# Summing the squares of x on the tensor engine, tile by tile, in a two-layer hybrid decoder step

## The chip, the cores and the metric

One NeuronCore of a Trainium2 chip runs the whole program as one launch. The metric is the device time of one execution in microseconds (us). The engines are called as in the profile: PE (TensorE matmuls), PEld (TensorE weight loads), DVE (VectorE), ACT (ScalarE), POOL (GpSimd), SP (SyncE, which issues most of the DMAs).

## The reference, cut to what matters

Two layers, each with four blocks that start with an RMSNorm of the running activation and end with an RMSNorm of the block's output:

```python
def rmsnorm(x, g):
    xf = x.astype(jnp.float32)
    y = xf * lax.rsqrt(jnp.mean(xf * xf, axis=-1, keepdims=True) + EPS)
    return (y * g.astype(jnp.float32)).astype(x.dtype)
...
    h = x + 0.5 * rmsnorm(swiglu(rmsnorm(x, n_f1_pre), w_f1_gate, w_f1_up, w_f1_down), n_f1_post)
    u = rmsnorm(h, n_mix_pre)
    proj = u @ w_in
...
    h = h + rmsnorm(mix, n_mix_post)
    h = h + 0.5 * rmsnorm(swiglu(rmsnorm(h, n_f2_pre), w_f2_gate, w_f2_up, w_f2_down), n_f2_post)
    gate = jax.nn.sigmoid(rmsnorm(h, n_ple_pre) @ w_ple_gate)
    h = h + rmsnorm((p_emb.astype(h.dtype) @ w_ple_proj) * gate, n_ple_post)
```

The model width is 1024, there are 256 prompt tokens and 64 sample tokens (320 in all), the FFN width is 2816. What the change touches is the mean of squares inside the norm at the start of each block ("the norm of x"): 4 per layer, 8 in all. The norms at the end of a block ("the norm of y") are computed in a similar way and stay as they are.

## The kernel before

Activations are kept transposed: x is 8 tiles (KT) of 128 model columns by 320 tokens, in fp32. One pass over the 8 tiles feeds each block's first products; the norm's factor is applied after the product, so the products can start before the sum of squares is known. The blocks are numbered stage 0 (first FFN), 1 (mixer), 2 (second FFN) and 3 (the gate of the per-layer embeddings). Each engine has its own instruction stream, written out by hand, and waits on semaphores named by stage and tile (wait_of).

At the start of a stage:
- DVE updates x tile by tile (norm_out, L1125 to L1137), and where the stage's products are split, it also makes u_lo, the low part of the scaled tile (rest_of_u, L1118).
- ACT, in make_u (L811), scales tile j into u_hi (u in stage 1), then writes the square of tile j into one of 4 slots of sq. From tile 4 on it must wait until the slot is free, here until POOL has added the older square (L819). Further work can be put between the tiles: in stage 0 of layer 0 the splits of the first weight tiles, in stage 3 evictions and splits.
- POOL, in add_squares (L681), adds the squares of tiles 0 to 6 into sumsq, six additions in a row.
- PE runs the products. In stages 0 and 2 (ffn, L1608) the first two pairs of gate and up tiles are done k by k: for each of the 8 tiles of u, 12 matmuls (2 tiles, gate and up, 3 split terms each, L1595 to L1597). Then pair 2 follows; in its middle stand the two calls of mean (L1562): 3 matmuls with sumsq as stationary operand and 3 with the eighth square, each 128x128 stationary by one column of the constant 1/1024, which leave the mean of squares of each token in a column of PSUM. Stage 3 has the same form (L2043 to L2061), stage 1 does 4 fp32 matmuls for each tile (L1753 to L1762) and the mean after the pass.
- Behind the mean: ACT takes the root (root_of), DVE the reciprocal (column_of), PE spreads it over the partitions (spread_of_r, L1575), ACT keeps it as r_pre (keep_r_pre), and only then go on the evictions of the first tiles.

Weights come through a ring of 4 slots of 1 MB; SP issues the loads in a fixed order. Each tile is split into a high part by ACT (split_hi) and a low part by DVE (split_lo), three tiles ahead. For layer 0, stage 0 DVE's order is L1209 to L1215: u_lo of tiles 0 to 3, split_lo of weight tile 0, u_lo of tiles 4 to 7, split_lo of tiles 1 and 2; PE starts its first pass when weight tiles 0 and 1 are both split (L1615).

In stage 1 PE needs, right behind its pass and the mean, p_tok, the embeddings of the tokens, which it transposes (L1766 to L1771). SP issues that load (L609, L611) behind the loads of the mixer's first weights and behind 16 reads of the page table into registers (L601); it waits for the end of the first FFN (L608), not for the pass of stage 1.

Of the kernel before, what the change touches and what calls it, by code (L numbers as in the profile page):

```python
# [269 lines left out]
def build(nc, A, O, totals):  # L270
# [25 lines left out]
    with ctx:  # L296
# [55 lines left out]
        sq = place("sq", [P, 4 * T + P - TS])  # L352
# [119 lines left out]
        x_ready = sig("x_ready")  # L472
        ms_ready, root_ready, r_col_ready, r_spread = (
# [37 lines left out]
        def sq_tile(j, a=0, b=T):  # L511
            return sq[:, j % 4 * T + a:j % 4 * T + b]
# [158 lines left out]
        def _(pool):  # L671
# [4 lines left out]
            pool.memset(sq[:, 4 * T:], 0.0).then_inc(*once(pads_ready))  # L676
# [4 lines left out]
            def add_squares(L, side, stage):  # L681

                for j in range(1, ADDS + 1):
                    wait_of(pool, square_ready, L, side, stage, j)
                    if j > 1:
                        wait_of(pool, square_added, L, side, stage, j - 1)
                    first = sq[:, 0:T] if j == 1 else sumsq[:, 0:T]
                    pool.tensor_tensor(sumsq[:, 0:T], first, sq[:, j % 4 * T:j % 4 * T + T], ALU.add  # L688
                                       ).then_inc(*named(square_added, L, side, stage, j))
# [29 lines left out]
            for L in counts.layers():  # L719
                add_squares(L, "x", 0)  # L720
# [3 lines left out]
                add_squares(L, "x", 1)  # L724
# [69 lines left out]
                add_squares(L, "x", 2)  # L794
                hidden_rest(L, 2)
                add_squares(L, "y", 2)
                add_squares(L, "x", 3)
# [5 lines left out]
        def _(act):  # L803
# [7 lines left out]
            def make_u(L, stage, norm, between=None):  # L811

                dst = u if stage == 1 else u_hi
                for j in range(KT):
                    wait_of(act, x_ready, *x_before(L, stage, j))
                    act.activation(dst[:, j, :], x[:, j, :], ACT.Copy, scale=gains[:, norm, L, j:j + 1]
                                   ).then_inc(*named(u_ready, L, stage, j))
                    if j >= 4:
                        wait_of(act, square_added, L, "x", stage, sums_before(j))  # L819
                    act.activation(sq_tile(j), x[:, j, :], ACT.Square  # L820
                                   ).then_inc(*named(square_ready, L, "x", stage, j))
                    for todo in (between or {}).get(j, ()):
                        todo()
# [83 lines left out]
            for L in counts.layers():  # L907
                first = (L, "gateup1", 0)
                if L == 0:
                    act.wait_ge(pads_ready.sem, 5)  # L910
                    make_u(L, 0, 0, {3: [lambda: split_hi(first)], 7: [lambda: split_hi(ahead(first, 1)),
                                                                       lambda: split_hi(ahead(first, 2))]})
# [156 lines left out]
        def _(dve):  # L1069
# [135 lines left out]
            for L in counts.layers():  # L1205

                if L == 0:
# [3 lines left out]
                    split_lo(first)  # L1211
                    for j in range(4, KT):
                        rest_of_u(L, 0, 0, j)
                    split_lo(ahead(first, 1))
# [330 lines left out]
        def _(pe):  # L1545
# [28 lines left out]

            def spread_of_r(L, side, stage):  # L1575
# [32 lines left out]
            def ffn(L, which, stage):  # L1608
# [10 lines left out]
                for k in range(KT):  # L1619
                    wait_of(pe, u_lo_ready, L, stage, k)  # L1620
                    for n in range(2):
                        half_of(n, 0, first=k, end=k + 1)
                        half_of(n, 1, first=k, end=k + 1,
                                last=named(tile_done, L, f"gateup{which}", n) if k == KT - 1 else None)
                for n in range(2, FT):
# [3 lines left out]
                    if n == 2:  # L1629
                        half_of(n, 0, end=KT // 2)  # L1630
                        mean(L, "x", stage, 0)
                        mean(L, "x", stage, 1)
# [109 lines left out]
            for L in counts.layers():  # L1742
# [20 lines left out]
                mean(L, "x", 1, 0)  # L1763
                mean(L, "x", 1, 1)
# [278 lines left out]
                for c in range(KT):  # L2043
                    wait_of(pe, u_lo_ready, L, 3, c)
                    for j in range(4):
                        gate(j, first=c, end=c + 1, last=named(tile_done, L, "ple_tile", j) if c == KT - 1 else None)
                        if c == KT - 1 and j % 2:
                            same(tile_done, L, "ple", j // 2)
                for j in range(4, KT):
# [6 lines left out]
                    if j == 4:  # L2056
                        gate(j, end=KT // 2)
                        mean(L, "x", 3, 0)
                        mean(L, "x", 3, 1)
# [56 lines left out]
```

## Time and profile before

| | us |
|---|---|
| median of 3 runs | 1739.24 |
| lowest and highest | 1734.85, 1739.85 |
| the profiled execution | 1740.34 |
| span of its trace | 1738.2 |
| PE busy in the span | 1608.2 (93%) |
| POOL busy | 507.4 (29%) |

The span is the profiled stretch on the core, the rest of the execution's time lies around it. A line of the profile names the source line, engine, operation and tiles. PE counts as busy from a matmul's start to its modelled end, so overlapping matmuls each have a duration longer than the distance at which they follow one another. The chain of waits is the chain of work that ended last, followed back from the end: each piece has a start, a length and what ran; a piece of a matmul there is the time until the next one, and its count has matmuls and weight loads together. PEclk is the granted clock of TensorE as a share of 2.4 GHz: 1.00 or 0.50.

### The profile page before, as it was taken

What the parts mean: (1) busy time and instruction counts of PE and PEld (TensorE: products, weight loads), DVE (VectorE), ACT (ScalarE), POOL (GpSimd) and SP (SyncE); (2) the same over time, 40 slices, a digit from 0 to 9 for tenths busy, and PEclk for the clock granted to TensorE, in tenths of its full rate; (3) what the DMA queues carried; (4) which work ended last, traced back from release to release, by engine and by line L of the source; (5) the groups of instructions that cost most, each with busy time, mean ns of one, the idle gap of its engine ahead of it and who ended that gap; (6) DMA issues with size and microseconds to landing.
All of it is one profiled execution on the core that took longest, in us unless ns stands there. A gap on an engine that the chain in (4) does not pass through costs nothing.

```text
span 1738.2 us, 23711 instructions
## 1 busy us (share of the span) xinstructions
PE 1608.2 (93%) x9796; PEld 1459.4 (84%) x9796; DVE 897.0 (52%) x1303; ACT 583.4 (34%) x792; POOL 507.4 (29%) x395
## 2 busy tenths in 40 slices
PE   5999998998888899999789999989979879999996
PEld 4999996666747899999779999856767579999996
DVE  3755432347645576534656553322684547654454
ACT  3433232221225433334543333312211534333452
POOL 2554211212311265410226441111142024553011
PEclk9999998999878899999989999999997689999997
DMA  6655463462024355455325545454501254555530
GB/s 173 165 151 138 133 157 76 126 146 73 25 57 119 105 143 155 134 161 177 97 74 146 146 123 151 116 136 98 154 25 31 73 146 106 153 154 143 150 120 31
DMA packets 375791, 207.98 MB, mean 120 GB/s; under 512 B 50426, under 2 KB 372900, under 8 KB 375556
## 3 DMA queue, kind: packets, MB, share of 16 engines
q1 hardware_dynamic: 373732, 199.13, 42.3%
q0 software_dynamic: 1664, 5.54, 1.1%
q8 instruction: 77, 1.26, 0.3%
q10 hardware_dynamic: 288, 1.81, 0.3%
q14 instruction: 30, 0.25, 0.0%
HBM read 199.60 MB, written 6.85 MB: 119 GB/s over the span
## 4 chain that ended last, share of the span: by engine, by line
PE 86%; DVE 8%; ACT 3%; DMA 2%; issue 1%; POOL 1%; SPq 0%; POOLq 0%; DVEq 0%
PE ps L1595 20%; PE ps L1596 20%; PE ps L1597 20%; PE ps L1586 12%; DVE slot_lo L1115 2%; PE ps L1757 2%; PE ps L1894 1%; PE ps L1854 1%; PE ps L1570 1%; PE ps L1579 1%; ACT slot_hi L830 1%; PE ps L1735 1%; PE ps L1929 1%; PE ps L1911 1%; DMA p_tok<-in_p_sample 1%
## 5 line engine op out<-in xcount | busy, mean ns | idle before, releaser
L1595 PE MATMUL ps<-u_hi,slot_hi 128*128 128x320 f32 x1536 | 485.5, 316 | 27.7 <-DVE slot_lo L1115 19.6
L1596 PE MATMUL ps<-u_lo,slot_hi 128*128 128x320 f32 x1536 | 478.5, 312 | 0.0
L1597 PE MATMUL ps<-u_hi,slot_lo 128*128 128x320 f32 x1536 | 477.4, 311 | 0.0
L1115 DVE TENSOR_TENSOR slot_lo<-slot,slot_hi 128x2048 fp32r<-128x2048 f32 (+1 forms) x164 | 334.5, 2040 | 233.6 <-ACT slot_hi L830 233.5
L830 ACT ACTIVATE slot_hi<-slot 128x2048 fp32r<-128x2048 f32 (+1 forms) x164 | 279.9, 1707 | 393.5 <-DMA slot<-in_w_f_up 271.6
L1595 PEld LDWEIGHTS ps<-u_hi,slot_hi 128*128 128x128 f32 x1536 | 293.0, 191 | 29.9 <-issue 19.5
L697 POOL TENSOR_TENSOR hidden_tmp<-gate_out,up_out 128x320 f32<-128x320 f32 x88 | 226.5, 2573 | 295.6 <-ACT gate_out L894 295.3
L1597 PEld LDWEIGHTS ps<-u_hi,slot_lo 128*128 128x128 f32 x1536 | 293.1, 191 | 0.0
L1596 PEld LDWEIGHTS ps<-u_lo,slot_hi 128*128 128x128 f32 x1536 | 292.9, 191 | 0.0
L1596 PE MATMUL ps<-hidden_lo,slot_hi 128*128 128x320 f32 x704 | 217.8, 309 | 0.0
L1597 PE MATMUL ps<-hidden_hi,slot_lo 128*128 128x320 f32 x704 | 217.8, 309 | 0.0
L1595 PE MATMUL ps<-hidden_hi,slot_hi 128*128 128x320 f32 x704 | 217.3, 309 | 0.0
L1148 DVE TENSOR_TENSOR gate_in<-ps,r_pre 128x320 f32<-128x320 f32 x88 | 43.1, 490 | 206.7 <-PE ps L1597 196.7
L688 POOL TENSOR_TENSOR sumsq<-sumsq,sq 128x320 f32<-128x320 f32 x80 | 79.0, 987 | 240.3 <-ACT sq L852 195.8
L1586 PE MATMUL ps<-u,slot 128*128 128x320 f32 x512 | 147.9, 450 | 0.0
L1586 PEld LDWEIGHTS ps<-u,slot 128*128 128x128 f32 x512 | 100.4, 198 | 42.8 <-issue 6.1
L1595 PEld LDWEIGHTS ps<-hidden_hi,slot_hi 128*128 128x128 f32 x704 | 132.4, 188 | 0.0
L1596 PEld LDWEIGHTS ps<-hidden_lo,slot_hi 128*128 128x128 f32 x704 | 132.2, 188 | 0.0
L1597 PEld LDWEIGHTS ps<-hidden_hi,slot_lo 128*128 128x128 f32 x704 | 132.0, 188 | 0.0
L688 POOL TENSOR_TENSOR sumsq<-sq 128x320 f32<-128x320 f32 x16 | 20.6, 1288 | 306.9 <-ACT sq L852 177.8
L1155 DVE TENSOR_TENSOR hidden_hi<-gate_out,up_out 128x320 fp32r<-128x320 f32 x88 | 102.7, 1167 | 0.0
L700 POOL TENSOR_TENSOR hidden_lo<-hidden_tmp,hidden_hi 128x320 fp32r<-128x320 f32 x88 | 77.1, 876 | 37.6 <-DVE hidden_hi L1155 37.6
(284 smaller groups left out, 1853.6 us busy)
## 6 DMA issues: line engine op xcount, KB each, us to landing
slot<-in_w_f_gate SPq DMA_DIRECT2D x88, 512.0 KB, 4.0
slot<-in_w_f_up SPq DMA_DIRECT2D x88, 512.0 KB, 5.3
slot<-in_w_f_down SPq DMA_DIRECT2D x64, 704.0 KB, 4.6
slot<-in_w_in SPq DMA_DIRECT2D x16, 1024.0 KB, 5.2
slot<-in_w_in SPq DMA_DIRECT2D x32, 256.0 KB, 4.3
slot<-in_w_ple_gate SPq DMA_DIRECT2D x8, 1024.0 KB, 5.2
state<-in_state_hgrn SPq DMA_DIRECT2D x8, 512.0 KB, 6.1
slot<-in_w_out SPq DMA_DIRECT2D x16, 256.0 KB, 4.4
```

The source lines that it names most:

```text
L688: pool.tensor_tensor(sumsq[:, 0:T], first, sq[:, j % 4 * T:j % 4 * T + T], ALU.add).then_inc(*named(square_added, L, side, stage, j))
L697: ch.add(pool.tensor_tensor(hidden_tmp[:, h, :], gate_out[:, h, :], up_out[:, h, :], ALU.mult))
L700: pool.tensor_tensor(hidden_lo[:, n, :], hidden_tmp[:, h, :], hidden_hi[:, n, :].bitcast(F32), ALU.subtract).then_inc(*named(hidden_ready, ...
L830: act.activation(hi_of(name), slots[SLOT_OF[name]][:, 0:size_of(name)], ACT.Copy).then_inc(*named(hi_ready, *name))
L1115: dve.tensor_tensor(lo_of(name), slots[SLOT_OF[name]][:, 0:size_of(name)], hi_of(name).bitcast(F32), ALU.subtract).then_inc(*named(lo_read ...
L1148: dve.tensor_tensor(gate_in[:, h, :], ps[:, bank, 0:T], r_pre[:, :], ALU.mult).then_inc(*named(gate_scaled, L, which, n))
L1155: dve.tensor_tensor(hidden_hi[:, n, :], gate_out[:, h, :], up_out[:, h, :], ALU.mult).then_inc(*named(hidden_hi_ready, L, which, n))
L1586: ins = pe.matmul(bank, weights(k), rhs[k], start=(k == 0), stop=(k == n - 1))
L1595: pe.matmul(bank, hi(k), rhs_hi[k], start=(k == 0), stop=False)
L1596: pe.matmul(bank, hi(k), rhs_lo[k], start=False, stop=False)
L1597: ins = pe.matmul(bank, lo(k), rhs_hi[k], start=False, stop=(k == n - 1))
L1757: ins = pe.matmul(ps[:, MIX_BANK[2 * i + k], 0:T], s[:, c, 128 * k:128 * k + 128], u[:, c, :], start=(c == 0), stop=(c == KT - 1))
```

## The change

In each pass PE now takes every square as it comes: after the matmuls of tile k stand three matmuls with square k as stationary operand and one column of 1/1024, accumulated over all 8 tiles in the token columns (add_square). Square 7 goes where the mean stood. For the norm of x POOL adds nothing any more. A slot of sq is free when PE has used it (square_used), so ACT's square of tile j waits for PE's tile j - 4. Each slot of sq gets its own zeroed pad. In layer 0, stage 0 the split of weight tile 1 is moved ahead of tiles 4 to 7 on ACT and on DVE, because PE must be past its first tile before ACT can go on with square 4.

```diff
-        sq = place("sq", [P, 4 * T + P - TS])
+        sq = place("sq", [P, 4 * (T + P - TS)])
...
         def sq_tile(j, a=0, b=T):
-            return sq[:, j % 4 * T + a:j % 4 * T + b]
+            at = j % 4 * (T + P - TS)
+            return sq[:, at + a:at + b]
...
-            pool.memset(sq[:, 4 * T:], 0.0).then_inc(*once(pads_ready))
+            pool.memset(sq[:, :], 0.0).then_inc(*once(pads_ready))
...
             for L in counts.layers():
-                add_squares(L, "x", 0)
                 hidden_rest(L, 1)
                 add_squares(L, "y", 0)
                 pool.wait_ge(late_in.sem, 16)
-                add_squares(L, "x", 1)
...
                 add_squares(L, "y", 1)
-                add_squares(L, "x", 2)
                 hidden_rest(L, 2)
                 add_squares(L, "y", 2)
-                add_squares(L, "x", 3)
                 add_squares(L, "y", 3)
...
                     if j >= 4:
-                        wait_of(act, square_added, L, "x", stage, sums_before(j))
+                        wait_of(act, square_used, L, stage, j - 4)
                     act.activation(sq_tile(j), x[:, j, :], ACT.Square
                                    ).then_inc(*named(square_ready, L, "x", stage, j))
...
-                    make_u(L, 0, 0, {3: [lambda: split_hi(first)], 7: [lambda: split_hi(ahead(first, 1)),
-                                                                       lambda: split_hi(ahead(first, 2))]})
+                    make_u(L, 0, 0, {3: [lambda: split_hi(first), lambda: split_hi(ahead(first, 1))],
+                                   7: [lambda: split_hi(ahead(first, 2))]})
                     act.dma_start(late_table[:, :], A["late"]).then_inc(*dma(late_in))
...
                     split_lo(first)
+                    split_lo(ahead(first, 1))
                     for j in range(4, KT):
                         rest_of_u(L, 0, 0, j)
-                    split_lo(ahead(first, 1))
                     split_lo(ahead(first, 2))
...
+            def add_square(L, stage, k):
+
+                wait_of(pe, square_ready, L, "x", stage, k)
+                for t in range(3):
+                    ins = pe.matmul(ps[:, 7, T + t:T + t + 1], sq_tile(k, t * P, t * P + P), mean_model[:, 0:1],
+                                    start=(k == 0 and t == 0), stop=(k == KT - 1), skip_group_check=True)
+                ins.then_inc(*(named(ms_ready, L, "x", stage) if k == KT - 1 else named(square_used, L, stage, k)))
...
                         half_of(n, 1, first=k, end=k + 1,
                                 last=named(tile_done, L, f"gateup{which}", n) if k == KT - 1 else None)
+                    if k < KT - 1:
+                        add_square(L, stage, k)
...
                     if n == 2:
                         half_of(n, 0, end=KT // 2)
-                        mean(L, "x", stage, 0)
-                        mean(L, "x", stage, 1)
+                        add_square(L, stage, KT - 1)
                         half_of(n, 0, first=KT // 2)
                         spread_of_r(L, "x", stage)
...
                             if k == 1:
                                 same(tile_done, L, kind, i)
-                mean(L, "x", 1, 0)
-                mean(L, "x", 1, 1)
+                    add_square(L, 1, c)
...
                         if c == KT - 1 and j % 2:
                             same(tile_done, L, "ple", j // 2)
+                    if c < KT - 1:
+                        add_square(L, 3, c)
...
                     if j == 4:
                         gate(j, end=KT // 2)
-                        mean(L, "x", 3, 0)
-                        mean(L, "x", 3, 1)
+                        add_square(L, 3, KT - 1)
                         gate(j, first=KT // 2, last=named(tile_done, L, "ple_tile", j))
                         spread_of_r(L, "x", 3)
```

## Rows read from the trace of the kernel before

**Rows 1.** Page, the chain that ended last: share of the span by engine.

```profile
PE 86%; DVE 8%; ACT 3%; DMA 2%; issue 1%; POOL 1%; SPq 0%; POOLq 0%; DVEq 0%
```

**Rows 2.** Waits of PE: line waited for, us in total, times, longest us.

```profile
PE ps L1595 <- DVE slot_lo L1115: 19.6, 7, 10.7
...
PE ps L1770 <- DMA p_tok<-in_p_sample: 8.0, 2, 4.2
```

**Rows 3.** L688, POOL's additions: ns min/median/max, starts; who waited (us, times).

```profile
L688 POOL TENSOR_TENSOR sumsq<-sumsq,sq x80: 859/882/2725, 15.4 to 1717.3; 128x320 f32<-128x320 f32 x80
...
  PE ps L1570: 13.2, 2
```

**Rows 4.** Chain of waits at 871 us, layer 0's last norm of y.

```profile
873.05 2.74 PE ps L1570 x12
```

**Rows 5.** Stretches, layer 0's passes of stages 0, 2, 3 (times, busy us, PEclk, DMA).

```profile
27.70:45.80 18.10, 18.10 (x110) 18.10 (x110) 1.92 (x1) 0.00 (x0) 0.00 (x0) 1.00 0.07 21
...
580.20:599.70 19.50, 19.50 (x121) 19.50 (x121) 11.99 (x20) 5.85 (x13) 6.04 (x6) 0.87 0.13 39
828.00:845.00 17.00, 17.00 (x122) 17.00 (x120) 11.46 (x15) 8.38 (x14) 4.52 (x5) 1.00 0.16 44
```

**Rows 6.** Chain of waits around one half of a mean, layer 0's third norm of y.

```profile
818.95 0.56 PE ps L1570 x6
819.51 0.25 PE ps L1595
819.76 0.15 PE ps L1596
```

**Rows 7.** Chain of waits around a whole mean, layer 0's third norm of x.

```profile
598.55 1.23 PE ps L1570 x12
599.79 0.26 PE ps L1595
```

**Rows 8.** Chain of waits behind layer 0's pass of stage 1.

```profile
290.19 5.22 DMA p_tok<-in_p_sample
...
295.45 1.90 PE ps L1770 x6
297.36 1.47 PE ps L1579 x6
```

**Rows 9.** Stretches there: us, PE, PEld, DVE, ACT, POOL busy, PEclk, DMA share, GB/s.

```profile
291.30:295.10 3.80, 0.00 (x0) 0.00 (x0) 0.17 (x1) 0.26 (x1) 0.00 (x0) 1.00 1.17 311
295.50:302.00 6.50, 6.50 (x18) 4.36 (x19) 1.69 (x4) 1.83 (x4) 0.00 (x0) 0.50 0.51 106
```

**Rows 10.** SP's queue at the same place: start, us, line, issue.

```profile
287.55 2.03 SPq L557 DMA_DIRECT2D slot<-in_w_in  x4
289.63 0.52 SPq L609 DMA_DIRECT2D p_tok<-in_p_prompt  x1
```

**Rows 11.** L601, SP's reads of the page table: ns min/median/max, starts.

```profile
L601 SPq TENSOR_LOAD <-in_page_table_ptr x32: 815/819/1586, 259.5 to 1138.9; - x32
```

**Rows 12.** DVE at the start of the program, in order of time.

```profile
19.81 2.94 DVE L1115 TENSOR_TENSOR slot_lo<-slot,slot_hi 128x2048 fp32r<-128x2048 f32 x1
22.68 2.54 DVE L1121 SCALAR_TENSOR_TENSOR u_lo<-x,gains,u_hi 128x320 fp32r<-128x320 f32 x4
25.14 4.48 DVE L1115 TENSOR_TENSOR slot_lo<-slot,slot_hi 128x2048 fp32r<-128x2048 f32 x2
```

**Rows 13.** ACT at the start of the program, in order of time.

```profile
15.77 1.90 ACT L830 ACTIVATE slot_hi<-slot 128x2048 fp32r<-128x2048 f32 x1
17.57 0.55 ACT L816 ACTIVATE u_hi<-x,gains 128x320 fp32r<-128x320 f32 x1
18.02 0.46 ACT L820 ACTIVATE sq<-x 128x320 f32<-128x320 f32 x1
...
20.82 3.70 ACT L830 ACTIVATE slot_hi<-slot 128x2048 fp32r<-128x2048 f32 x2
```

**Rows 14.** POOL's memset of a 768-column tile.

```profile
0.75 0.74 POOL L674 MEMSET kv_tok<- 128x768 f32 x1 [0.29 <-POOLq L2112]
```

More of the change, by code:

```diff
@@ L472, in build @@
         x_ready = sig("x_ready")
+        square_used = sig("square_used")
         ms_ready, root_ready, r_col_ready, r_spread = (
@@ L686, in add_squares @@
                         wait_of(pool, square_added, L, side, stage, j - 1)
-                    first = sq[:, 0:T] if j == 1 else sumsq[:, 0:T]
-                    pool.tensor_tensor(sumsq[:, 0:T], first, sq[:, j % 4 * T:j % 4 * T + T], ALU.add
+                    first = sq_tile(0) if j == 1 else sumsq[:, 0:T]
+                    pool.tensor_tensor(sumsq[:, 0:T], first, sq_tile(j), ALU.add
                                        ).then_inc(*named(square_added, L, side, stage, j))
```

## The prediction

> **What bounds the kernel now.** I read the chain that ended last first: 86% of the span lies on PE and 1% on POOL [rows 1]. So the question is not what POOL is spared, but what PE is given to do. Next the waits of PE and the row of the additions that go [rows 2, 3]. PE waited for POOL's sums only twice (13.2 us), and both times were at a norm of y, in stage 3, which the change leaves as it is; the first of them ends at 873 us [rows 4]. For a norm of x PE never waited for POOL. Then the stretches of the passes in which the squares are made: from the first matmul to behind the mean PE is busy without a gap, 18.1 of 18.1, 19.5 of 19.5 and 17.0 of 17.0 us [rows 5], and the same three in layer 1. What is put into these passes lengthens them. Last, the two places where PE does stand idle and the change touches what lies before: the start of the program (10.7 us until slot_lo, the longest of its line) and p_tok in stage 1 (8.0 us in two waits, 4.2 and 3.8) [rows 2].
>
> **What is removed.** POOL loses 6 additions in each of 8 norms, 48 of 96, at a median of 0.88 us [rows 3], some 42 us of busy time. As no PE wait hangs on them, this is worth nothing by itself; POOL's later work (the rests of the hidden tiles) waits for other engines. The longer memset (1536 columns instead of 64) costs POOL under 1.5 us by the 768 columns in 0.74 us [rows 14], ahead of ACT's first tile: ACT is at its first weight split at 15.77 us [rows 13]. I cost both at 0.
>
> **What PE gets.** Per norm it did 6 one-column matmuls in one place; now it does 8 triples, 7 of them between the tiles of the pass. The price of one triple is on record: half a mean takes 0.56 us on the chain between two runs of split matmuls, and the first matmul behind it then 0.25 instead of 0.15 us [rows 6], so 0.56 + 0.25 - 0.15 = 0.66 us. A whole mean of six costs 1.23 + 0.26 - 0.15 = 1.34 us [rows 7], twice that, so the price grows with the number. Per pass: 8 x 0.66 - 1.34 = 3.94 us more. For stages 0, 2 and 3 of two layers that is **6 x 3.94 = 23.6 us**, all of it exposed, as those passes have no gap. A triple that falls into the slow start of a pass costs twice as much (six took 2.74 us there [rows 4]), but the slow stretch then holds fewer of the long matmuls, so if the clock rises at the same moment the sum stands. Bounds: 0.56 a triple, if the slower matmul behind it is an artefact (6 x (8 x 0.56 - 1.34) = 18.8), and 0.70 with a little for the semaphore (25.6).
>
> The page "TensorE: Matmul & The Clock Gate" of the Trainium skill says, under LDWEIGHTS (loading the stationary operand), that a weight load takes its columns divided by 1.2 ns, 107 ns for 128, and under Step-by-step that it runs under the matmul before it. By that a triple would be an estimated 0.32 us, the six passes 6 x (8 x 0.32 - 1.34) = 7.3 us instead of 23.6. The rows above show twice the price, and I go by them; what the mechanism would do here is a rival below.
>
> **Stage 1.** Here PE ends its pass and the mean at about 291.3 us, idles, and p_tok lands at 295.4 [rows 8, 9]. Does the landing move when the pass grows? SP issues p_tok at 289.63, right behind the mixer's loads [rows 10], and those stand behind 16 page-table reads a layer, which start at 259.5 us [rows 11], 30 us earlier. So p_tok hangs on the FFN's end and on SP's own queue, not on this pass. The pass grows by 7 triples and the mean shrinks by one, at 1.23/2 = 0.62 us in a stream that is fp32 anyway: 8 x 0.62 - 1.23 = 3.7 us, just inside the idle 4.2 and 3.8 us. Cost 0, at most 0.2 if a triple is 0.66.
>
> And something is gained: in the idle stretch nothing runs on PE, and behind it the granted clock is 0.50 (1.2 GHz) from 295.5 to 302.0, 6.5 us in which PE is busy throughout [rows 9] with the transposes, the spreading (1.90 and 1.47 us [rows 8]) and the first key tiles. With the squares in the gap the idle time is under 0.5 us; the clock should stay at 2.4 GHz, and the same work take about half: 3.2 us less per layer, **-6.5 us** in all. Bounds: 0 if the clock falls all the same, or if what follows is then late for another reason. SP's next mixer loads are the candidate, but PE needs them only after the transposes of the pages.
>
> **The start of layer 0.** DVE's second slot_lo is moved ahead of four u_lo, which hold it for 25.14 - 22.68 = 2.46 us, and the first slot_lo took 2.94 us beside POOL's additions, the later two 2.24 each [rows 12]. Without additions PE starts its first pass 2.46 + 0.70 = 3.16, say **3.1 us** earlier. This needs ACT's split of weight tile 1 by then: it moves to 17.6 us behind the first split, ends at 19.5, and is wanted at 22.1 [rows 12, 13]. If its data were later than that (they were there at 20.82, when it ran before), 0.6 us of the gain goes.
>
> **The new waits.** ACT's square of tile j now waits for PE's triple j - 4. Behind it on ACT stand u_hi of the next tiles, the splits between the tiles of stages 0 and 3, the load of the late table and the root. The chain from a freed slot is square 0.46, u_hi 0.55 [rows 13], u_lo 0.64 (2.54 for four [rows 12]), 1.65 us and some latencies, and it frees tile j + 1 while PE still has four tiles of 12 x 0.15 = 1.8 us [rows 6] to do before it wants it. So PE is covered by some 5 us; if that cover were gone, u_lo would be late next, up to 1.65 us per tile for three tiles. In layer 0 the split of weight tile 2 now stands behind square 7, and so behind PE's triple 3: about 24.5 + 4 x (1.8 + 0.66) = 34.3 us plus square, split 1.9 and slot_lo 2.2 is 39, where the pass ends at 44 at the earliest, and a slow clock moves both. I cost it at 0, like the late table, wanted only after the first FFN. PE in turn waits for the square of each tile, which ACT ends 0.46 us behind its u_hi, while PE does 12 matmuls first: 0.
>
> **Sum.** 23.6 - 6.5 - 3.1 = +14.0 us on the profiled 1740.3 (span 1738.2 and 2.1 around it). That execution lies 1.1 us above the median of the runs, 1739.2; against the median I forecast 1753.2.
>
> **Rivals.**
> - The clock falls in stage 1 all the same, or the earlier PE then waits for something else. For it: the clock stayed at 0.50 through the transposes and the spreading, although PE was busy [rows 9], so work of small matmuls does not always raise it. Against: what stood before its fall is an idle stretch, and that is gone. Time: 14.0 + 6.5 = +20.5, 1760.
> - The clock rises later in the four passes that start slow (stages 0 and 2), since a triple of small matmuls stands in the slow stretch. In the pass at 580 us PEclk is 0.87 over 19.5 us [rows 5], so some 2 x 0.13 x 19.5 = 5.1 us are slow; behind p_tok it was 6.5 [rows 9]. Price: with 6.5 us a pass loses (6.5 - 5.1)/2 = 0.7 us, and I allow twice that, 1.4: four passes give +5.6, 1758.8.
> - The other side, **not slower**: the weight loads of the squares run under the long matmuls around them. Place: each of the 48 triples; price: three matmuls at the distance of the split ones, 3 x 0.15 = 0.45 us [rows 6], as these load 128x128 weights too. Six passes then cost 6 x (8 x 0.45 - 1.34) = 13.6 us, and the sum is +4.0, 1743.2, no change. It decides from a triple of about 0.48 us downward, where the sum falls below 5.2 us; for a gain of that size a triple would have to cost 0.26. Against it: the triple in the same surroundings cost 0.66 [rows 6]. It is the rule of the Trainium skill cited above, at work in this kernel.
> - POOL's silence speeds DVE so much that PE profits elsewhere. For it: the 2.94 against 2.24 us [rows 12]. Against: no gap in the passes. It would give at most a few us, and I put it with the one above.
>
> **How the numbers follow.** The likeliest case, as summed, has 62%; the clock falling in stage 1 15%, the later rise 10%, not slower 10% (a third of it an actual gain), covers failing on ACT 3%. Low end: a triple at 0.56 gives 1748, and the runs of before lie 5 us apart, so the median of a few may be off by some 3: 1745. High end: the first rival at 1760 with a triple at 0.70 (+2.0): 1762. About 0.3%, 5.2 us, is what a measurement of this kernel tells from no change; above it on the slow side I put 0.87, within it 0.09 (two thirds of the not-slower case and a little of the likeliest), faster 0.04.
>
> **What would show it.** Right: in stages 0, 2 and 3 each triple takes about 0.56 us on the chain, with a first split matmul of 0.25 behind it; the stretch from the first matmul to behind the last triple is 3.9 us longer, PE without gaps; PE's first split matmul at about 24.5 us; PE's wait for p_tok below 0.5 us, and PEclk 1.00 behind it; POOL some 42 us less busy. Wrong: triples of 0.45 us or less, PE waits for u_lo or for a square inside a pass, p_tok landing later relative to the FFN's end, or PEclk 0.50 behind p_tok.

## The result, and the profile after

| | before | after |
|---|---|---|
| median, us | 1739.55 | 1760.68 |
| lowest and highest of 4 runs each | 1734.85, 1741.91 | 1759.64, 1763.94 |
| the profiled execution | 1740.34 | 1763.94 |
| span of its trace | 1738.2 | 1761.8 |

The ratio is 1.0128, 95% interval 1.0103 to 1.0153: slower by 1.3%. POOL's busy time fell from 507.4 to 461.6 us, PE's rose from 1608.2 to 1637.6. The profiled execution after lies 3.3 us above its median, so the traces are 23.6 us apart and the medians 21.1; what follows accounts for the traces. The chain that ended last, from the page of the kernel after (share of the span by engine):

```profile
PE 82%; DVE 8%; SPq 4%; ACT 3%; DMA 2%; issue 2%; POOL 1%; POOLq 0%; DVEq 0%
```

PE still ends last, POOL is at 1% as before [rows 1]. New is SPq with 4%, most of it the page-table reads (L603) ahead of p_tok. PE's waits of the kernel after (line waited for, us in total, times, longest us):

```profile
PE ps L1601 <- DVE slot_lo L1113: 15.9, 7, 7.0
PE ps L1568 <- POOL sumsq L690: 14.7, 2, 12.3
...
PE ps L1776 <- DMA p_tok<-in_p_sample: 3.9, 2, 2.6
```

The first wait for slot_lo is 3.7 us shorter than in [rows 2]. POOL is still waited for twice, at norms of y. p_tok is still waited for, 2.6 and 1.3 us.

**The triple.** The line of the triples (L1577) by itself in the kernel after: ns min/median/max, starts; and what PE waited for ahead of it:

```profile
L1577 PEld LDWEIGHTS ps<-early_table,sq x384: 187/192/337, 27.0 to 1723.2; 128*128 128x128 f32 x192
L1577 PE MATMUL ps<-early_table,sq x384: 164/250/353, 27.3 to 1723.2; 128*128 128x1 f32 x192
...
  ACT sq L818: 0.2, 1
```

PE has 384 matmul records and 384 weight loads on this line, and the program issues 192 matmuls there (8 norms, 8 tiles, 3 each). So each of these fp32 matmuls runs as two, each with a weight load of its own, while a split matmul has one record. The chain of waits in layer 0's pass of stage 3, at full clock (start, length, what; x6 are the six matmuls of one triple, as the chain counts matmuls alone, without the weight loads, also in the rows of the kernel before):

```profile
838.04 0.56 PE ps L1577 x6
838.60 0.26 PE ps L1601
...
840.48 0.56 PE ps L1577 x6
841.04 0.25 PE ps L1601
```

PE waited for a square once, for 0.2 us. A triple takes 0.56 us and the matmul behind it 0.25, as read off [rows 6]. Inside it one matmul starts 0.11 us after the other, so six come to 0.67 us, the same price. The same chain in layer 1's pass of stage 0, where the granted clock is 0.50:

```profile
896.45 1.07 PE ps L1577 x6
897.52 0.48 PE ps L1601
898.00 0.27 PE ps L1602
```

Here 1.07 + 0.48 - 0.27 = 1.28 us, and the six start 0.21 us apart. Stretches of the kernel after (us, busy of PE, PEld, DVE, ACT, POOL, PEclk, DMA share, GB/s): the start of layer 0's stage 2, of layer 1's stage 0, then the two places of p_tok:

```profile
582.90:591.30 8.40, 8.40 (x34) 8.40 (x35) 7.82 (x17) 3.74 (x8) 0.00 (x0) 0.50 0.01 2
892.95:905.30 12.35, 12.35 (x50) 12.35 (x50) 8.38 (x18) 4.67 (x10) 0.00 (x0) 0.50 0.00 1
...
295.20:297.70 2.50, 0.00 (x0) 0.00 (x0) 0.18 (x1) 0.21 (x1) 0.00 (x0) 1.00 0.91 191
297.80:304.50 6.70, 6.70 (x19) 4.55 (x20) 1.69 (x4) 1.83 (x4) 0.00 (x0) 0.50 0.51 116
...
1168.20:1169.30 1.10, 0.00 (x0) 0.00 (x0) 0.18 (x1) 0.22 (x1) 0.00 (x0) 1.00 0.65 140
1171.50:1175.00 3.50, 3.50 (x8) 2.16 (x7) 1.69 (x4) 1.77 (x4) 0.00 (x0) 0.51 0.48 108
```

The same two starts of passes in the kernel before:

```profile
580.18:585.30 5.12, 5.12 (x19) 5.12 (x20) 5.01 (x9) 2.74 (x7) 3.04 (x3) 0.50 0.00 0
880.63:885.70 5.07, 5.07 (x19) 5.07 (x20) 4.96 (x9) 2.70 (x7) 2.99 (x3) 0.50 0.02 5
```

PE is busy throughout in all four; the slow stretch grew from 5.1 to 8.4 and 12.4 us. In stage 1 there is still an idle stretch ahead of p_tok, and the clock is 0.50 behind it, in layer 1 from 2.1 us behind the first transpose. The chain of waits in layer 0 there, after:

```profile
290.91 0.72 SPq L611
291.67 6.01 DMA p_tok<-in_p_sample
297.73 1.90 PE ps L1776 x6
299.63 1.47 PE ps L1585 x6
```

Against [rows 8, 10], SP issues p_tok's first part 1.28 us later and the second lands 2.3 us later, while the pass ended 3.85 us later. The trace shows where SP lost the time: one load of the mixer's weights ahead of the page-table reads took 2.13 us to issue (at 257.65) instead of 0.92 (at 257.54), and the 16 reads took 28.0 us in both kernels; the load of p_tok's second part then took 6.01 us to land instead of 5.22. DVE's start, one line of before and two of after, in order of time:

```profile
17.35 2.54 DVE L1121 SCALAR_TENSOR_TENSOR u_lo<-x,gains,u_hi 128x320 fp32r<-128x320 f32 x4
```

```profile
17.37 1.93 DVE L1119 SCALAR_TENSOR_TENSOR u_lo<-x,gains,u_hi 128x320 fp32r<-128x320 f32 x4
19.21 4.49 DVE L1113 TENSOR_TENSOR slot_lo<-slot,slot_hi 128x2048 fp32r<-128x2048 f32 x2
```

The first four u_lo take 1.93 us instead of 2.54, and both slot_lo 4.49 together, where the first alone took 2.94 [rows 12]. PE's first split matmul starts at 23.92.

Where the time went, read as differences between the two traces at PE's landmarks (first matmul of a pass, end of the spreading, first transpose of the pages):

| part | predicted, us | measured, us |
|---|---|---|
| start, to PE's first split matmul | -3.1 | -3.7 |
| six passes of stages 0, 2, 3 | +23.6 | +28.3 |
| stage 1, from its pass to the pages, two layers | -6.5 | +2.6 |
| everything else | 0 | -3.6 |
| span | +14.0 | +23.6 |

The six passes one by one: layer 0 +3.8 (stage 0), +5.5 (stage 2), +4.1 (stage 3); layer 1 +7.4, +3.4, +4.1. Only those of stage 3, which never start slow, show the plain price.

### The profile page after: what moved, and what is told of

Same layout as the page of the kernel before. It is cut to its first block, busy times and chain, and to the rows that moved or that the text cites. A ratio compares the mean times of both kernels' runs of the same rounds, so it can differ in the third digit from the quotient of the medians.

```text
span 1761.8 us, 24198 instructions
## 1 busy us (share of the span) xinstructions
PE 1637.6 (93%) x10084; PEld 1490.0 (85%) x10084; DVE 881.5 (50%) x1303; ACT 583.6 (33%) x792; POOL 461.6 (26%) x347
## 4 chain that ended last, share of the span: by engine, by line
PE 82%; DVE 8%; SPq 4%; ACT 3%; DMA 2%; issue 2%; POOL 1%; POOLq 0%; DVEq 0%
PE ps L1601 20%; PE ps L1602 19%; PE ps L1603 19%; PE ps L1592 12%; SPq L603 3%; DVE slot_lo L1113 2%; PE ps L1577 2%; PE ps L1900 1%; ACT slot_hi L828 1%; PE ps L1742 1%; PE ps L1935 1%; PE ps L1860 1%; PE ps L1585 1%; DMA p_tok<-in_p_sample 1%; DMA slot<-in_w_f_up 1%
## 5 line engine op out<-in xcount | busy, mean ns | idle before, releaser
L1601 PE MATMUL ps<-u_hi,slot_hi 128*128 128x320 f32 x1536 | 488.1, 318 | 24.0 <-DVE slot_lo L1113 15.9
L690 POOL TENSOR_TENSOR sumsq<-sumsq,sq 128x320 f32<-128x320 f32 x40 | 39.8, 995 | 213.4 <-ACT sq L850 194.3
L690 POOL TENSOR_TENSOR sumsq<-sq 128x320 f32<-128x320 f32 x8 | 12.9, 1610 | 266.6 <-ACT sq L850 177.0
```

The lines of the kernel that those rows point to most:

```text
L690: pool.tensor_tensor(sumsq[:, 0:T], first, sq_tile(j), ALU.add).then_inc(*named(square_added, L, side, stage, j))
L1601: pe.matmul(bank, hi(k), rhs_hi[k], start=(k == 0), stop=False)
```

## The experiments

Each was timed against the kernel before on the same chip; its median there lay between 1739.0 and 1739.9. My theory after the result: a triple costs 0.68 us at full clock; in stages 0 and 2 the triples behind tiles 0 and 1 keep the clock at 0.50 for longer; in stage 1 nothing is gained as long as PE idles ahead of p_tok at all. The rivals: something else than the triples (the waits, DVE's or ACT's order) fills the passes; p_tok isn't what stage 1 waits for.

**1. Without, and with twice the triples.** In e1_no_triples, stages 0, 2 and 3 take only the triple of square 7: the squares of tiles 0 to 6 are left out of those means. In e2_triples_twice each triple there stands twice, the second into unused columns.

```diff
                         half_of(n, 1, first=k, end=k + 1,
-                                last=named(tile_done, L, f"gateup{which}", n) if k == KT - 1 else None)
-                    if k < KT - 1:
-                        add_square(L, stage, k)
+                                last=(named(tile_done, L, f"gateup{which}", n) if k == KT - 1 else
+                                      named(square_used, L, stage, k) if n == 1 else None))
```

(e1, and the same in stage 3; the slot of a square is freed by the last matmul of its tile.) And e2, behind the three matmuls of add_square:

```diff
+                if stage != 1:
+                    for t in range(3):
+                        ins = pe.matmul(ps[:, 7, T + 3 + t:T + 4 + t], sq_tile(k, t * P, t * P + P), mean_model[:, 0:1],
+                                        start=False, stop=(k == KT - 1), skip_group_check=True)
```

> The changed kernel, but in stages 0, 2 and 3 PE takes only the triple of square 7; the sums of squares of tiles 0 to 6 are left out there (stage 1 stays as changed), and a slot of sq is freed by the last matmul of each tile. Theory (the triples cost 0.66 us each on PE): 6 x 7 x 0.66 = 27.7 us below the changed kernel, 1733, and some us less still if the triples also keep the clock low; then it lies 4 to 10 us below the kernel before. Rival (the time lost is in waits of ACT or PE for slots and squares, not in the triples): no more than some 10 us below the changed kernel, above 1750.

> The changed kernel with each triple of stages 0, 2 and 3 done twice, the second into unused columns. Theory: 48 more triples at 0.62 to 0.68 us, plus 30 to 33 us, 1790 to 1794. Rival (their weight loads run under the long matmuls, 0.45 us a triple): plus 22 us or less, 1782. Second rival (the loss was the slow clock, which a second triple lengthens again): more than 38 us above the changed kernel.

Measured: 1727.62 us (0.9922, 0.9909 to 0.9936) and 1796.01 (1.0314, 1.0298 to 1.033). In stage 3 of layer 0, seven triples are 4.77 us (4.08 more than before with them, 0.69 less without): 0.68 each; the eight more of e2 are 5.39 us, 0.67 each. So the triples fill the passes, in stage 3 in proportion to their number; ACT's waits for a free slot, which e1 keeps, do not. Both totals missed what I expected by some us: e1 was lower, e2 higher. The misses point to the clock: in e2 the start of layer 0's stage 2 is slow for 15.3 us,

```profile
581.55:596.90 15.35, 15.35 (x64) 15.35 (x64) 8.48 (x18) 4.57 (x10) 0.00 (x0) 0.50 0.00 1
```

and in e1 for 3.5.

**2. The triples of tiles 0 and 1 later.** In stages 0 and 2 they stand behind tile 2, with the number of triples unchanged.

```diff
-                    if k < KT - 1:
-                        add_square(L, stage, k)
+                    for late in {2: (0, 1, 2), 3: (3,), 4: (4,), 5: (5,), 6: (6,)}.get(k, ()):
+                        add_square(L, stage, late)
```

> The changed kernel, but in stages 0 and 2 the triples of squares 0 and 1 stand behind tile 2, with that of square 2; their number is the same. Theory (a triple in the slow start of a pass keeps the clock at 1.2 GHz for longer): in the three passes of stages 0 and 2 behind a norm (580, 880 and 1433 us in the kernel before) the slow stretch is 3.5 to 5.6 us again, against 8.5, 12.4 and 3.8 in the changed kernel, and the time is 3 to 6 us below the changed kernel, 1755 to 1758. Rival (how long the clock stays low is chance, and the triples have no part in it): slow stretches of 8 to 12 us in one or two of the three passes again, and 1760 as before.

Measured: 1756.66 us (1.0101, 1.0086 to 1.0117), 4 us below the changed kernel's median, though the intervals overlap; so the stretches decide. They are, at the start of layer 0's stage 2 and layer 1's stage 0, then of stage 1 in layer 0, whose order was not touched, and of p_tok behind it:

```profile
577.95:583.00 5.05, 5.05 (x19) 5.05 (x20) 4.91 (x12) 2.71 (x6) 0.00 (x0) 0.50 0.00 0
886.45:890.20 3.75, 3.75 (x14) 3.75 (x15) 3.64 (x9) 2.18 (x6) 0.00 (x0) 0.50 0.01 2
270.40:279.30 8.90, 8.90 (x21) 6.15 (x22) 5.87 (x13) 4.40 (x10) 0.00 (x0) 0.50 0.00 0
297.35:303.00 5.65, 5.65 (x27) 4.05 (x28) 1.86 (x5) 2.10 (x5) 0.00 (x0) 1.00 0.49 112
```

8.4 and 12.4 us became 5.05 and 3.75, so these two starts are slow for longer when triples stand in the first tiles. In stage 1, the pass began slow for 8.9 us here against 2.8 in the changed kernel, though its order is the same, and grew so long that p_tok was there first; with no idle time ahead, the clock is 1.00 behind it.

The slow stretch of the passes, from the first matmul to where the granted clock rises, in all the runs (us; x0 is stage 0, and the number behind it the layer; stage 3 has none, and the first pass of the program stands below):

| kernel | x2, 0 | x0, 1 | x2, 1 | x1, 0 | x1, 1 |
|---|---|---|---|---|---|
| before | 5.2 | 5.1 | 5.1 | 3.8 | 3.4 |
| after | 8.4 | 12.4 | 3.9 | 2.8 | 3.9 |
| e1, no triples in x0, x2, x3 | 3.5 | 5.6 | 5.0 | 4.0 | 5.0 |
| e2, twice | 15.3 | 8.8 | 8.6 | 3.8 | 3.4 |
| e4, as after | 8.4 | 12.4 | 3.9 | 9.4 | 3.9 |
| e7, as after | 8.5 | 12.5 | 3.7 | 5.0 | 4.0 |
| e5, late in x0, x2 | 5.1 | 3.8 | 3.7 | 8.9 | 9.5 |
| e10, late in x0, x2 | 5.3 | 3.9 | 3.8 | 3.3 | 9.6 |
| e11, late in x1 too | 5.2 | 3.9 | 3.7 | 3.7 | 6.1 |

The first column and the second repeat in e4 and e7, so they are not chance from run to run. But in layer 1's stage 2 a triple in the first tiles changed nothing (3.9 and 3.7 with it, 3.7 to 5.1 without), unless it stood there twice; and in layer 1's stage 0 the double triples gave less than the single ones, 8.8 against 12.4. The four other kernels made from the one before (e3, e6, e8, e9) have 4.9 to 5.2 in the first three columns and 2.9 to 4.0 in the last two. The first pass of the program does not follow the theory. Its long matmuls start 0.27 us apart until the clock rises and 0.15 behind that; the clock's records begin with this rise, so [rows 5] show 1.00 for all of it. It is slow for 2.8 to 5.6 us without triples in its first tiles, 4.2, 3.6 and 8.1 with them (changed kernel, e4, e7), 3.2 with double ones, 2.9 to 5.7 with late ones.

**3. p_tok issued early, by ACT.** ACT issues p_tok's two loads ahead of the mixer, right behind the root of the first FFN's norm, instead of SP behind its queue; once in the kernel before (e3), once in the changed one (e4).

```diff
-                wait_of(sp, tile_done, L, "down1", 2 * KT - 1)
-                sp.dma_start(p_tok[:, 0:2, :], w("p_prompt", L).rearrange("l a (t p) d -> p (l a t) d", p=P)
-                             ).then_inc(*dma(embeddings_in))
-                sp.dma_start(p_tok[0:TS, 2, :], w("p_sample", L).rearrange("l b t d -> (l b t) d")
-                             ).then_inc(*dma(embeddings_in))
...
                 root_of(L, "y", 0)
+                act.dma_start(p_tok[:, 0:2, :], A["p_prompt"][L:L + 1].rearrange("l a (t p) d -> p (l a t) d", p=P)
+                              ).then_inc(*dma(embeddings_in))
+                act.dma_start(p_tok[0:TS, 2, :], A["p_sample"][L:L + 1].rearrange("l b t d -> (l b t) d")
+                              ).then_inc(*dma(embeddings_in))
```

> The kernel before, with p_tok issued by ACT behind the root of the first norm of y instead of by SP behind the page-table reads. Theory: PE's idle 8.0 us before p_tok go, and the clock stays at 2.4 GHz behind it (6.5 us): 8 to 14 us less, 1725 to 1731. Rival (what follows is bound by SP's later loads, so that the gain is given back at the key tiles or pages): 0 to 4 us less.

> The changed kernel with p_tok issued by ACT in the same way. Theory: with the cover of the p_tok wait gone the triples of stage 1 are exposed too; the distance to the kernel before with p_tok early is then 23.6 for six passes, 7.4 for two passes of stage 1 and 3.4 less at the start, +27.6 us, 1753 to 1759 in all. Rival (the passes lose to the clock and not to the triples): the distance is 20 us or less.

Measured: 1732.64 us (0.9956, 0.9942 to 0.997) and 1760.88 (1.012, 1.0105 to 1.0136), 28.2 apart. The wait for p_tok is gone from both, but in e3 another took its place, as the chain of waits shows:

```profile
288.93 5.37 DMA slot<-in_w_in
294.29 0.14 issue
294.43 8.61 PE ps L1585 x20
```

The key weights, issued at 288.93 behind the same page-table reads, are late next; in layer 0 PE waits 2.5 us and the clock is at 0.50 from 293.4. So p_tok was only the first of two things that hang on SP's queue. e4 gained nothing in time although its p_tok transposes ran at full clock: its pass of stage 1 in layer 0 started slow for 9.4 us.

**4. The page-table reads moved out of the way.** The 16 reads go behind the fourth weight tile of the first FFN, done once for both layers; in the kernel before (e6) and in the changed one (e7).

```diff
-                pages = [sp.value_load(A["page_table"][b:b + 1, n:n + 1], min_val=0, max_val=pool_pages - 1)
-                         for b in range(SEQS) for n in range(NPAGES)]
...
                 for n in range(FT):
                     gateup(L, 1, n)
+                    if L == 0 and n == 3:
+                        pages = [sp.value_load(A["page_table"][b:b + 1, n:n + 1], min_val=0, max_val=pool_pages - 1)
+                                 for b in range(SEQS) for n in range(NPAGES)]
```

> The kernel before with SP's 16 page-table reads done once, behind the fourth weight tile of the program, and kept for both layers, so that the mixer's loads and p_tok no longer stand behind them. Theory (what PE waits for behind the pass of stage 1 is SP's queue): no wait of PE for p_tok (8.0 us) nor for the key weights, PEclk 1.00 behind the pass: 10 to 16 us less, 1723 to 1729. Rival (another load is late next): 6 us less, as with p_tok alone.

> The changed kernel with the page-table reads moved in the same way. Theory: the triples of stage 1 are then exposed in full as well: 8 passes x 4.1 = 32.6, 3.7 less at the start and some 4 us for the slow clock: 32 to 34 us above the kernel before with the reads moved. Rival (stage 1 hides its triples also here): 24 us or less above it.

Measured: 1725.1 us (0.9916, 0.9903 to 0.993) and 1757.72 (1.011, 1.0095 to 1.0125), 32.6 apart. The chain of waits in e6:

```profile
290.54 1.23 PE ps L1571 x12
291.77 1.05 PE ps L1771 x6
292.82 0.81 PE ps L1580 x6
293.63 8.88 PE ps L1587 x32
```

and in e7:

```profile
294.50 0.56 PE ps L1578 x6
295.06 2.26 PE ps L1765 x8
297.32 0.56 PE ps L1578 x6
297.88 1.05 PE ps L1777 x6
...
299.75 8.88 PE ps L1593 x32
```

PE goes from the pass into the transposes without idling, the transposes take 1.05 instead of 1.90 us, the spreading 0.81 instead of 1.47 [rows 8], and the clock stays at 1.00:

```profile
291.65:297.65 6.00, 6.00 (x29) 4.25 (x29) 1.86 (x5) 2.10 (x5) 0.00 (x0) 1.00 0.40 112
```

This is worth 6.8 us in layer 0 and 6.9 in layer 1 (the shift of the first transpose of the pages against the kernel before). In the changed kernel it is worth 3.0 by the medians (the intervals overlap). By the traces stage 1 gains 8.0 us there against 14.3 in the kernel before, as its triples then stand where PE has no idle time to hide them, and 1.8 go back in the first pass with its slow start of 8.1 us. So 32.6 us is what the change costs where stage 1 hides none of it; the gain at the start, 3.5 us between these two traces, is already taken off.

The theory said that any idle time ahead of p_tok costs the gain. Other traces show that a very short one does not. In e2, PE idles for 0.54 us ahead of p_tok in layer 0, and the clock stays at 1.00:

```profile
300.60:306.60 6.00, 6.00 (x27) 4.30 (x28) 1.69 (x4) 1.83 (x4) 0.00 (x0) 1.00 0.53 110
```

There the stretch from the pass to the pages is 2.55 us shorter than in the kernel before. The clock stays at 1.00 also behind 0.11 us, in e1's layer 1. Behind 1.25 us (changed kernel, layer 1), 1.56 (e1, layer 0) and 1.67 (e2, layer 1) the clock is 0.50 for some 3.4 us, from 1.2 to 2.2 us behind the first transpose on; behind 2.6 us and more (changed kernel, layer 0; both layers of the kernel before and of e8) it is 0.50 for 6.8 us, from the first transpose or ahead of it.

**5. The order at the start alone.** The kernel before with only the new order of ACT and DVE at the start of layer 0; POOL's additions stay.

```diff
                     split_lo(first)
+                    split_lo(ahead(first, 1))
                     for j in range(4, KT):
                         rest_of_u(L, 0, 0, j)
-                    split_lo(ahead(first, 1))
```

(and on ACT split_hi of the same tile behind tile 3).

> The kernel before with only the other order at the start of layer 0 (weight tile 1 split ahead of tiles 4 to 7 of u on ACT and DVE); squares and sums as before. Theory: four u_lo are moved out of the way, 2.5 us, less what POOL's additions still cost the first slot_lo: PE starts its first pass at about 25 us and the time is 2 to 3.5 us less, 1736. Rival (the 3.7 us came from POOL's silence): PE starts at 27 us, no change.

Measured: 1736.29 us (0.9975, 0.9966 to 0.9984). DVE's start, and the additions on POOL beside it:

```profile
17.47 1.93 DVE L1121 SCALAR_TENSOR_TENSOR u_lo<-x,gains,u_hi 128x320 fp32r<-128x320 f32 x4
19.32 4.49 DVE L1115 TENSOR_TENSOR slot_lo<-slot,slot_hi 128x2048 fp32r<-128x2048 f32 x2
23.72 3.77 DVE L1121 SCALAR_TENSOR_TENSOR u_lo<-x,gains,u_hi 128x320 fp32r<-128x320 f32 x4
```

```profile
20.46 6.22 POOL L688 TENSOR_TENSOR sumsq<-sumsq,sq 128x320 f32<-128x320 f32 x3 [3.09 <-ACT sq L820]
```

PE starts at 24.02 against 23.92 in the changed kernel: the order alone gives the start its gain, the missing additions 0.1 us at most. With it the additions come later, at 20.46 instead of 18.56, so the first four u_lo are through before them. Beside them now are DVE's next four u_lo, 3.77 instead of 1.93 us, for which PE does not wait. The Trainium skill says on the page "SBUF — State Buffer", section Who interferes with whom, that a DVE instruction with two SBUF inputs contends with a GpSimd instruction that reads SBUF; the trace agrees (3.77 beside the additions, 1.93 without). Which of the two loses is not the same everywhere: the two slot_lo, also with two inputs and in part beside the additions, kept their 4.49 us, while the three additions took 6.22 us, against a median of 0.88 each [rows 3].

**6. What gains, put together.** The kernel before with the edits of 5 and of e6 (e9): neither needs the squares on PE.

> The kernel before with the two parts that gained when run alone: the new order at the start of layer 0 (2 to 3.5 us less) and the page-table reads moved ahead of the mixer's loads (14.5 us less). They lie 260 us apart and share no engine's queue at the same time, so if both causes are as I read them the gains add: 16.5 to 18 less than the kernel before, 1721 to 1723. If PE's start only moves a wait further on, as the last 0.9 us of the start did, the sum is smaller: 14 to 15 less, 1725.

Measured: 1723.79 us (0.9902, 0.9887 to 0.9917), 15.9 less, between what full and no addition of the gains would give. It is faster than the kernel before and the changed one. Its interval overlaps that of e6 alone; by the traces the start adds 2.0 us (span 1722.5 against 1724.5).

**7. The late triples again, without the wait for p_tok.** e7 with the edit of 2 (e10), and with triples 0 and 1 behind tile 2 in stage 1 as well (e11).

```diff
-                    add_square(L, 1, c)
+                    for late in {2: (0, 1, 2), 3: (3,), 4: (4,), 5: (5,), 6: (6,), 7: (7,)}.get(c, ()):
+                        add_square(L, 1, late)
```

> The changed kernel with the page-table reads moved ahead, and in stages 0 and 2 the triples of squares 0 and 1 behind tile 2. Theory (a triple in the slow stretch at the start of a pass makes that stretch longer): the same 4 us as for the changed kernel alone, against the kernel with the page reads moved, 1753 to 1755; stage 1's pass, whose triples stand as before, keeps its long slow stretch in layer 0 (8 us or more). Rival (the late triples gained by something else, as the order of the waits): another sum, and slow stretches that don't match.

> As the kernel beside it, but in stage 1 as well the triples of squares 0 and 1 stand behind tile 2. Theory: stage 1's slow stretch in layer 0 falls from 8 us or more to about 4, which is worth half the difference, about 2 us, and the time is 1751 to 1753. Rival: in stage 1 all matmuls are fp32 anyway, and what stretches the slow time there is something else, so that nothing changes, 1753 to 1755.

Measured: 1755.95 us (1.009, 1.0076 to 1.0103) and 1755.38 (1.0095, 1.0079 to 1.011). Against e7 that is 1.8 us less, not 4, with intervals that overlap, and the two do not differ from one another. The stretches at the starts of layer 0's stage 2, layer 1's stage 0, and stage 1 of both layers, in e10:

```profile
576.42:581.70 5.28, 5.28 (x20) 5.28 (x21) 5.14 (x12) 2.70 (x6) 0.00 (x0) 0.50 0.00 0
885.00:888.90 3.90, 3.90 (x15) 3.90 (x16) 3.79 (x9) 2.32 (x6) 0.00 (x0) 0.50 0.01 2
271.20:274.50 3.30, 3.30 (x7) 2.10 (x8) 3.19 (x8) 3.05 (x8) 0.00 (x0) 0.50 0.01 2
1131.95:1141.50 9.55, 9.55 (x22) 6.57 (x23) 5.90 (x13) 4.42 (x10) 0.00 (x0) 0.50 0.10 24
```

In these two passes the theory holds again (5.3, 3.9). In stage 1 my expectation fell: layer 0 started slow for 3.3 us, not over 8, and the long stretch, 9.6, came in layer 1, in the same order of instructions; it took back what the other passes had gained. In stage 1, 14 passes have this order: four are slow for 8.9 to 9.6 us, the others for 2.8 to 5.0; without triples ten passes have 2.9 to 4.0. Late triples there gave 3.7 and 6.1. So that a triple in the first tiles lengthens the slow start of stage 1 is suggested and not shown, and what decides between the short and the long one stays open.

## Why the prediction was right or wrong

The forecast was slower by 14.0 us, 1753.2. It came to 21.1 by the medians, 1760.7, inside the range of 1745 to 1762, and to 23.6 on the traces. By its steps:

- **POOL's additions are worth nothing: right.** 45.8 us of POOL's busy time went, PE's waits for POOL stayed at two, and e8 shows 0.1 us of the start for them. The longer memset (1.38 us) is not on the path.
- **The triple: right, a little small.** 0.66 us foreseen, 0.68 measured (e1, e2); a pass at full clock grew by 4.08, not 3.94. Six make 24.5 of the 28.3 us. The rival by which the weight loads are hidden (0.45) is out by e1 and e2. The prediction had the price from rows, but in this rival and in the estimate of 0.32 us it counted three matmuls and weight loads in a triple, and PE runs six. The Trainium skill's page "TensorE: Matmul & The Clock Gate" gives, under LDWEIGHTS, columns divided by 1.2 ns for a weight load, an estimated 107 ns for 128 columns and 0.64 us for six loads. The trace agrees at full clock, where the matmuls of a triple, each with its load, start 112 ns apart; at half clock it is 214 ns.
- **"If the clock rises at the same moment the sum stands": wrong.** The remaining +3.8 us of the passes (28.3 - 24.5) is a clock that rises later: +1.5 in layer 0's stage 2, +3.3 and -0.7 in layer 1's stages 0 and 2, -0.3 at the start of layer 0. The mechanism was a rival, at +5.6 for four passes; e5 and e10 confirm its place for layer 0's stage 2 and layer 1's stage 0, the triples of the first tiles. I had the price of about the right size, but as even over the passes; it is 0 or below in two and 3.3 us in one, and why is open.
- **Stage 1, the term of -6.5: wrong, and the step that failed.** It measured +2.6, 9.1 us of the 9.6 by which the sum missed. The pass grew as foreseen (3.73 us more in layer 0, 3.7 forecast). But the step "p_tok hangs on the FFN's end and on SP's own queue, not on this pass" took p_tok's landing as fixed: it came 2.3 us later in layer 0 and 1.4 later, from the start of the pass, in layer 1, so 2.6 and 1.3 us of idle time stayed, and the clock went to 0.50 behind both, in layer 1 for 3.5 us. The reason given for the gain is sound: with no idle time ahead the clock does stay at 1.00 (e5, e6, e7), and with 0.54 us too (e2). The margin was too thin: 4.2 and 3.8 us of idle time against 3.7 of new work left 0.5 and 0.1 to close by calculation, and a load behind SP's queue moves by more than that from one kernel to the next (in e2 it takes 5.35 us, in e1 6.26). In layer 0, 1.2 us of the delay lie in one slow issue ahead of the page-table reads and 0.8 in a longer load of p_tok itself; why these took longer stays open. And e3 shows a second late load behind the first one, which I had named as a bound and looked for in the wrong place (the weights after the pages, not those of the keys).
- **The start: right in size**, -3.7 for -3.1; the four u_lo ahead, faster by 0.6, are the rest. One of its reasons fell: the 0.70 us that I put down to the missing additions came in e8 with the additions in place. Of e8's 3.6 us at the start, 0.9 was lost again before the second FFN.
- **The new waits: right.** 0.2 us for a square, once; ACT's waits for PE's triples did not reach PE.
- **Not foreseen: -3.6 us elsewhere,** in stretches that the change doesn't touch. One of them is the end: from the last pass of stage 3 to the last spreading the granted clock is 0.88 after and 0.82 before, worth 1.2 us:

```profile
1725.90:1746.30 20.40, 15.14 (x91) 14.37 (x90) 10.10 (x18) 10.27 (x20) 6.85 (x6) 0.88 0.00 0
```

```profile
1701.10:1722.70 21.60, 16.34 (x90) 15.56 (x89) 9.79 (x18) 10.21 (x20) 6.83 (x6) 0.82 0.00 1
```

The first line is after, the second before. Another 1.9 us lie in layer 1's mixer. That the slow stretches fall on other work there is read from the traces; why they do was not tried.

So the right sign and price of the main term stand beside a gain that did not come. The other misses nearly cancel, by luck: +4.7 in the passes, -3.6 elsewhere, -0.6 at the start. The time that came is that of my first rival, 1760, and half of its mechanism: the clock did fall in stage 1, but with the idle stretch still there, not without it.

## What to carry to other kernels

Work moved from an idle engine to the one that sets the end costs its full price there, and that price is best read from the same instructions in the same surroundings on the chain, not from the length of one. A hoped gain from closing an idle stretch needs a margin: if what PE waits for is a load in a long queue, find what stands ahead of it, and move that; moving 16 register reads a layer gave 14.8 us where the waits for p_tok were 8.0 [rows 2], since the slow clock behind them went too. Small matmuls between the first long ones of a pass that starts slow are worth a try some tiles later: here that gave 4.0 and 1.8 us by the medians, with overlapping intervals, and 5.4 us in two passes by the traces (e5).

## What the runs showed of the hardware

- In two of the passes that start slow the slow stretch got longer, from 5.1 to 8.4 and 12.4 us with PE busy throughout, when groups of three one-column fp32 matmuls stood between the first tiles, and was short again (3.8 to 5.3 us) when the first two groups stood behind the third tile. In others it did not change, or not in every kernel.
- Ahead of the transposes of p_tok, PE idled for 0.1 to 5.3 us. Behind 0.11 and 0.54 us the granted clock stayed at 1.00; behind 1.25 to 1.67 us it fell to 0.50 for some 3.4 us, 1.2 to 2.2 us after PE had begun again; behind 2.6 to 5.3 us it was 0.50 for 6.8 us. The transposes of p_tok took 1.05 us with no idle time ahead (e6) and 1.90 us at 0.50.
- An fp32 matmul of 128x128 by one column ran as two weight loads and two matmuls (384 records of each for 192), 0.11 us apart at full clock and 0.21 at half.
- A register read of the page table on SP blocks the DMA issues behind it: the 16 of one layer took from 259.5 us to the next issue at 287.55 [rows 10, 11], 28 us.
